# Gate epilogue of a hybrid encoder step: low halves shared by two engines, first group of turns moved behind tile 5

## The chip, the cores and the metric

The kernel runs on one core of one Trainium2 chip. The metric is the device time of one launch in microseconds (us). TensorE is called PE in the rows (PEld is its loading of weights), VectorE DVE, ScalarE ACT, GpSimd POOL, SyncE SP.

## What is computed

The reference is one layer of a streaming encoder trunk for 320 token rows (256 prompt, 64 sample): attention and a gated MLP branch, a mixture of 64 experts with one shared expert, a layer norm, and at the very end a gated addition. Only that end matters here:

```
x = layer_norm(ALPHA * x + ff, ln2_g, ln2_b)
x = x + jax.nn.sigmoid(x @ ple_w_gate) * (p @ ple_w_proj)
```

`x` has 320 rows and 1024 columns, `ple_w_gate` is 1024 x 1024.

## The kernel before

Data is kept transposed: a column of `x` lies on a partition and the 320 tokens lie along the free dimension, so the 1024 output columns are eight tiles (0 to 7) of 128 columns, and the 1024 inputs are eight chunks `k`. After the last pair of experts, from 791 us on, the kernel computes the norm and the gate.

**Two parts of a number.** Every fp32 number of the gate's product is split in a high part (a rounded copy, made by ScalarE) and a low part (original minus high part). A product takes three matmuls for each chunk: high by high, high by low, low by high. A tile's weights come in two halves of four chunks each (half 0: k 0 to 3, half 1: k 4 to 7). `high_gate` (L877, ScalarE) writes the high part of one half, 128 x 512 numbers, to the buffer `split`; the low part of it is written by `low_half` (L548, GpSimd) for tiles 2 to 7, and by `low_gate` (L1327, VectorE) for tiles 0 and 1. `split` holds two tiles, so the high part of tile t+2 waits until TensorE has used the same half of tile t (`gate_used`).

**TensorE.** `gate_chunk` (L1817) does the 24 matmuls of a tile, 322 columns each. In tile 0 they are interleaved with those of the variance (L1842). Then tiles 1 to 7 follow. Before a half, TensorE waits for its low part (`gate_low`); before tile 3 and later ones it also waits until VectorE has taken the PSUM bank of three tiles before (`gate_scaled`). `gate_turn(g)` (L1831) transposes finished tiles of a group back to rows. The groups are tiles 0 to 3, 4 to 6, and 7. Group 0 is turned after tile 4, group 1 after tile 7, group 2 last. A turn waits until VectorE has finished the last tile of its group (`yT_ready`).

**VectorE, for each tile in this order:** `scale_gate` (L1354) multiplies the product in PSUM with the reciprocal deviation and writes it to SBUF; `scale_x2` (L1357) scales the normed row; after ScalarE's sigmoid (L910) the multiplication by the projection (L1372); then the addition (L1374), which makes the tile finished (`yT_ready`). The last three read two tensors in SBUF each. Ahead of tile 0 there is a reciprocal (L1350) that waits for ScalarE's square root (L896).

**ScalarE, for each tile t in this order:** the two high parts of tile t+2 (for t from 1 to 5; those of tile 2 come ahead of the square root), the sigmoid of tile t, and, behind the sigmoid of tile 4, three copies of the turned rows of group 0 out of PSUM (`y_rows`, L902). SyncE sends rows off (L526) as soon as they are copied.

Everything here is one fixed order for each engine, written out by hand; the engines meet only through semaphores.

Of the kernel before, what the change touches and what calls it, by code (L numbers as in the profile page):

```python
# [25 lines left out]
F32 = mybir.dt.float32  # L26
# [3 lines left out]
ALU = mybir.AluOpType  # L30
# [4 lines left out]
P = 128  # L35
# [11 lines left out]
def trunk_step(nc, x_prompt, x_sample, cache_k, cache_v, p_prompt, p_sample, ln_in_g, ln_in_b, w_in,  # L47
# [5 lines left out]
    KD = D // P  # L53
# [24 lines left out]
    with ExitStack() as ctx:  # L78
        def sb(name, shape, dt=F32):
            return ctx.enter_context(nc.sbuf_tensor(name, shape, dt))  # L80

        def sem(name):
            return ctx.enter_context(nc.semaphore(name))
# [6 lines left out]
        parts = sb("parts", [P, 2 * 3 * D], F32R)  # L90
# [3 lines left out]
        split = sb("split", [P, 4, 2, 4 * P], F32R)  # L94
# [98 lines left out]
        gate_w = [ring[:, PEXP * e:PEXP * e + 4 * D].rearrange("p (k d) -> p k d", k=4) for e in range(2)]  # L193
# [163 lines left out]
        gate_scaled = sem("gate_scaled")  # L357
        yT_ready = sem("yT_ready")
        gate_high = sem("gate_high")
        gate_low = sem("gate_low")  # L360
        gate_used = sem("gate_used")
        gate_sig = sem("gate_sig")
        gate_rows = sem("gate_rows")
# [7 lines left out]
        GATE_GROUPS = ((0, 4), (4, 7), (7, 8))  # L371
        GATE_ORDER = [(t, h) for t in range(KD) for h in range(2)]
# [12 lines left out]
        def cols(t):  # L385
            return slice(P * t, P * t + ROWS[t])
# [144 lines left out]
        def _(pool):  # L531
# [13 lines left out]
            def low_half(raw, part, signal):  # L545

                part = part.rearrange("p h (k n) -> p h k n", k=4)
                pool.tensor_tensor(part[:, 1, :, :], raw, part[:, 0, :, :].bitcast(F32), ALU.subtract).then_inc(signal, 1)  # L548
# [79 lines left out]
                pool.tensor_tensor(accT[:, k, :], accT[:, k, :], sharedT[k], ALU.add).then_inc(shared_added, 1)  # L628

            for tile in range(2, KD):  # L630
                for half in range(2):
                    pool.wait_ge(gate_high, GATE_ORDER.index((tile, half)) + 1)
                    low_half(gate_w[half][:, :, P * tile:P * (tile + 1)], split[:, 2 * (tile % 2) + half, :, :], gate_low)


        @block.scalar
        def _(act):
# [32 lines left out]
            with act.Fori(0, FIRST_STEPS) as i:  # L670
                for b in range(4):
                    tile = 4 * i + b
# [26 lines left out]
            for i in range(1, 4 * (CHUNK_STEPS - FIRST_STEPS)):  # L699
                tile = FIRST_T + i  # L700
# [4 lines left out]
                if 2 <= i < 13:  # L705
                    place = min((i - 2) // 4, 2)
                    t = GROUP_ORDER[place]
# [49 lines left out]
            for o in range(KD):  # L757
                tile = OUT_T + o
# [140 lines left out]
            def y_rows(g, t):  # L899
                act.wait_ge(gate_rows, 3 * g + t + 1)  # L900
                k0, k1 = GATE_GROUPS[g]
                nc.scalar.activation(y_out[0:ROWS[t], t, P * k0:P * k1], PS[0:ROWS[t], 2 + 3 * (g % 2) + t, 0:P * (k1 - k0)], ACT.Copy)\  # L902
                    .then_inc(y_ready[t], 1)

            for tile in range(KD):
                if 1 <= tile < KD - 2:
                    for half in range(2):
                        high_gate(tile + 2, half, 2 * tile + half + 1)
                act.wait_ge(gate_scaled, tile + 1)
                nc.scalar.activation(sgT[:, tile, 0:TOK], sgT[:, tile, 0:TOK], ACT.Sigmoid, bias=sgT[:, tile, TOK:TOK + 1]).then_inc(gate_sig, 1)  # L910
                for g in range(2):
                    if tile == GATE_GROUPS[g][1]:
                        for t in range(3 - g):
                            y_rows(g, t)
            for t in range(2):
                y_rows(2, t)


        @block.vector
        def _(dve):  # L920
# [3 lines left out]
            def step(ins):  # L924

                ins.then_inc(own[0], 1)
                steps[own[0]] += 1
                return steps[own[0]]

            def after(n):  # L930
                dve.wait_ge(own[0], n)
# [198 lines left out]
            for u in range(KD):  # L1130
# [9 lines left out]
                for half in range(2):  # L1140
                    tile, bank = BRANCH_ORDER[2 * (u % 4) + half], 2 * (u % 4) + half
# [182 lines left out]
            def low_gate(tile, half):  # L1324
                parts = split[:, 2 * (tile % 2) + half, :, :].rearrange("p h (k n) -> p h k n", k=4)
                dve.wait_ge(gate_high, GATE_ORDER.index((tile, half)) + 1)
                nc.vector.tensor_tensor(parts[:, 1, :, :], gate_w[half][:, :, P * tile:P * (tile + 1)],  # L1327
                                        parts[:, 0, :, :].bitcast(F32), ALU.subtract).then_inc(gate_low, 1)

            for tile in range(2):  # L1330
                for half in range(2):
# [7 lines left out]
            def low_x2(k):  # L1339
                dve.wait_ge(x2_high, k + 1)  # L1340
                nc.vector.scalar_tensor_tensor(out=gateT[:, 1, k, 0:TOK], in0=accT[:, k, :], scalar=ln2col[:, 0, k:k + 1],  # L1341
                                               in1=gateT[:, 0, k, 0:TOK].bitcast(F32), op0=ALU.mult, op1=ALU.subtract).then_inc(x2_low, 1)

            for k in range(KD):
                nc.vector.tensor_tensor(accT[:, k, :], accT[:, k, :], PS[:, MEAN_BANK, 0:TOK], ALU.subtract).then_inc(centred_x2, 1)
                if k:
                    low_x2(k - 1)
            low_x2(KD - 1)
            dve.wait_ge(std2_ready, 1)
            after(step(nc.vector.reciprocal(rstdT[:, 0:TOK], stdT)))  # L1350

# [4 lines left out]
            def scale_x2(k):  # L1356
                return step(nc.vector.scalar_tensor_tensor(out=accT[:, k, :], in0=accT[:, k, :], scalar=ln2col[:, 0, k:k + 1], in1=rstdT[:, 0:TOK],  # L1357
                                                           op0=ALU.mult, op1=ALU.mult))
# [9 lines left out]
            for tile in range(KD):  # L1368
                scale_gate(tile)
                scaled = scale_x2(tile)  # L1370
                dve.wait_ge(gate_sig, tile + 1)
                after(step(nc.vector.tensor_tensor(sgT[:, tile, 0:TOK], sgT[:, tile, 0:TOK], pleT[:, tile, :], ALU.mult)))  # L1372
                after(scaled)
                nc.vector.scalar_tensor_tensor(out=sgT[:, tile, 0:TOK], in0=accT[:, tile, :], scalar=ln2col[:, 1, tile:tile + 1],  # L1374
                                               in1=sgT[:, tile, 0:TOK], op0=ALU.add, op1=ALU.add).then_inc(yT_ready, 1)
# [5 lines left out]
        def _(pe):  # L1381
# [440 lines left out]
            def gate_turn(g):  # L1822

                k0, k1 = GATE_GROUPS[g]
                pe.wait_ge(yT_ready, k1)
                if g == 2:
                    for t in range(3):
                        pe.wait_ge(y_ready[t], 1)
                for t in range(3):
                    for j in range(k0, k1):  # L1830
                        ins = pe.transpose(PS[0:ROWS[t], 2 + 3 * (g % 2) + t, P * (j - k0):P * (j - k0 + 1)], sgT[:, j, cols(t)],  # L1831
                                           ident[:, :])
                    ins.then_inc(gate_rows, 1)

            pe.wait_ge(gate_low, 4)
            fill(8, 7)

            for k in range(KD):
# [5 lines left out]
            for tile in range(1, KD):  # L1844
                if tile > 2:
                    pe.wait_ge(gate_scaled, tile - 2)
                for k in range(KD):
                    if k % 4 == 0:
                        pe.wait_ge(gate_low, GATE_ORDER.index((tile, k // 4)) + 1)
                    gate_chunk(tile, k)  # L1850
                for g in range(2):
                    if tile == GATE_GROUPS[g][1]:
                        gate_turn(g)
            gate_turn(2)


# [29 lines left out]
```

## Time and profile before

| What | Value |
|---|---|
| Median of 3 runs | 842.48 us (842.07 to 842.58) |
| Profiled execution, its own time | 842.49 us |
| Its span in the trace | 840.6 us |
| TensorE busy | 815.8 us, 97% of the span |
| VectorE, ScalarE, GpSimd busy | 380.6, 271.3, 56.9 us |
| Granted TensorE clock, mean | 0.999 of 2.4 GHz |

The span is 1.9 us shorter than the time: that part lies around the traced instructions. Times in the rows count from the start of the span. A busy TensorE means that its time is filled with matmuls; what it does while another engine is late shows as idle time in front of a matmul.

### The profile page before, as it was taken

How to read it: one execution, taken by the hardware profiler on the slowest of the kernel's cores; microseconds unless marked ns; L12 is line 12 of the kernel's file. 1: busy time of each engine (PE TensorE's matmuls, PEld its weight loads, DVE VectorE, ACT ScalarE, POOL GpSimd, SP SyncE). 2: the span in 40 equal slices, each digit the busy share in tenths (PEclk: the TensorE clock that was granted, in tenths of full speed). 3: DMA queues.
4: the chain of work that ended last, by engine and by line, in shares of the span. 5: the costliest groups of instructions: out<-in, count | busy, mean ns of one | idle time of the engine just before them, and what ended most of it. 6: DMA issues, size and time to landing. Idle time of an engine off the chain costs nothing.

```text
span 840.6 us, 13492 instructions
## 1 busy us (share of the span) xinstructions
PE 815.8 (97%) x4983; PEld 563.7 (67%) x4983; DVE 380.6 (45%) x838; ACT 271.3 (32%) x508; POOL 56.9 (7%) x64
## 2 busy tenths in 40 slices
PE   4999999999989999999999999999999999999996
PEld 4999999999969555545555655654654654654696
DVE  6534487758387523413413413413413404404585
ACT  2335557754454620220220220220220220220463
POOL 1111102100002400000000000000000000000052
PEclk9999999999999999999999999999999999999999
DMA  7596525557913289999999999999999999999201
GB/s 238 161 261 193 192 87 164 162 198 280 366 60 139 101 366 382 424 383 384 424 382 381 425 383 384 424 383 381 424 384 380 424 382 385 424 382 377 118 1 63
DMA packets 66042, 249.02 MB, mean 296 GB/s; under 512 B 5856, under 2 KB 37040, under 8 KB 41440
## 3 DMA queue, kind: packets, MB, share of 16 engines
q1 hardware_dynamic: 64848, 244.70, 74.2%
q0 software_dynamic: 1152, 3.95, 1.6%
q8 instruction: 17, 0.28, 0.1%
q14 instruction: 9, 0.07, 0.0%
q10 hardware_dynamic: 16, 0.02, 0.0%
HBM read 245.62 MB, written 3.03 MB: 296 GB/s over the span
## 4 chain that ended last, share of the span: by engine, by line
PE 88%; DVE 7%; DMA 2%; SPq 1%; ACT 1%; issue 0%; PEldq 0%; ACTq 0%
PE PS L1694 26%; PE PS L1420 20%; PE PS L1710 13%; PE PS L1724 9%; PE PS L1663 9%; PE PS L1817 2%; DMA weight_ring<-in_w_in_dram 1%; PE PS L1703 1%; DMA expert_ring<-in_ln_in_b_dram 1%; PE PS L1671 1%; DVE expert_ring L1374 1%; DVE xs L950 1%; PE PS L1385 1%; DVE parts L1254 1%; PE PS L1392 1%; PE PS L1812 1%
## 5 line engine op out<-in xcount | busy, mean ns | idle before, releaser
L1694 PE MATMUL PS<-expert_ring,z 128*64 128x512 f32 x1024 | 223.9, 594 | 0.0
L1420 PE MATMUL PS<-parts,split 128*128 128x320 f32 x1344 | 200.0, 310 | 1.7 <-PEq L1410 1.1
L1420 PEld LDWEIGHTS PS<-parts,split 128*128 128x128 f32 x1344 | 197.2, 188 | 3.1 <-issue 1.9
L1694 PEld LDWEIGHTS PS<-expert_ring,z 128*64 128x64 f32 x1024 | 71.9, 137 | 138.6 <-issue 138.2
L1710 PE MATMUL PS<-expert_ring,z 128*64 128x512 f32 x512 | 114.0, 596 | 0.0
L1294 DVE TENSOR_TENSOR split<-PS,split 128x512 fp32r<-128x512 f32 x64 | 44.3, 691 | 140.3 <-ACT split L846 139.8
L986 DVE TENSOR_TENSOR split<-weight_ring,split 128x512 fp32r<-128x512 f32 x106 | 76.1, 735 | 68.6 <-ACT split L656 68.5
L832 ACT ACTIVATE z<-PS 128x256 f32<-128x256 f32 x32 | 12.3, 383 | 272.9 <-PE PS L1694 272.9
L656 ACT ACTIVATE split<-weight_ring 128x512 fp32r<-128x512 f32 x112 | 69.2, 629 | 95.3 <-PE PS L1420 82.1
L1281 DVE SCALAR_TENSOR_TENSOR z<-PS,z 128x256 f32<-128x256 f32 x32 | 15.5, 484 | 182.9 <-ACT z L832 182.9
L1663 PEld LDWEIGHTS PS<-marks,parts 128*128 128x128 f32 x640 | 78.7, 191 | 14.0 <-issue 13.8
L1663 PE MATMUL PS<-marks,parts 128*128 128x256 f32 x640 | 85.0, 287 | 0.0
L1724 PEld LDWEIGHTS PS<-marks,split 128*128 128x128 f32 x512 | 75.1, 188 | 14.1 <-issue 13.0
L1724 PE MATMUL PS<-marks,split 128*128 128x320 f32 x512 | 80.4, 314 | 0.0
L1710 PEld LDWEIGHTS PS<-expert_ring,z 128*64 128x64 f32 x512 | 34.8, 136 | 65.3 <-issue 64.9
L846 ACT ACTIVATE split<-PS 128x512 fp32r<-128x512 f32 x64 | 38.2, 597 | 79.2 <-PE PS L1710 79.2
L1298 DVE TENSOR_TENSOR z<-z,PS 128x320 f32<-128x320 f32 x128 | 54.3, 482 | 11.7 <-PE PS L1724 10.1
L817 ACT ACTIVATE z<-PS 128x512 f32<-128x512 f32 x64 | 38.2, 597 | 47.8 <-PE PS L1663 47.8
L548 POOL TENSOR_TENSOR split<-expert_ring,split 128x512 fp32r<-128x512 f32 x12 | 16.8, 1416 | 521.6 <-ACT split L877 521.6
L1817 PE MATMUL PS<-parts,split 128*128 128x322 f32 x192 | 32.2, 321 | 0.0
L1817 PEld LDWEIGHTS PS<-parts,split 128*128 128x128 f32 x192 | 29.1, 189 | 1.5 <-DVE parts L1341 0.2
L1235 DVE TENSOR_TENSOR marks<-z 128x256 fp32r<-128x256 f32 x51 | 18.6, 420 | 6.5 <-PE PS L1663 6.0
(237 smaller groups left out, 549.0 us busy)
## 6 DMA issues: line engine op xcount, KB each, us to landing
expert_ring<-in_exp_w_dram SPq DMA_DIRECT2D x192, 1024.0 KB, 10.1
weight_ring<-in_w_in_dram SPq DMA_DIRECT2D x36, 512.0 KB, 4.5
weight_ring<-in_w_out_dram SPq DMA_DIRECT2D x8, 512.0 KB, 4.6
expert_ring<-in_ple_w_gate_dram SPq DMA_DIRECT2D x2, 2048.0 KB, 11.9
weight_ring<-in_w_branch_b_dram SPq DMA_DIRECT2D x4, 512.0 KB, 4.2
weight_ring<-in_w_branch_a_dram SPq DMA_DIRECT2D x4, 512.0 KB, 5.2
weight_ring<-in_shared_w_dram SPq DMA_DIRECT2D x4, 512.0 KB, 7.2
xs<-in_x_prompt_dram SPq DMA_DIRECT2D x2, 512.0 KB, 4.1
```

What stands on the lines that cost most here:

```text
L656: nc.scalar.activation(split[:, 2 * (place % 2) + half, 0, :].rearrange("p (k n) -> p k n", k=4), raw, ACT.Copy)\
L817: nc.scalar.activation(xgT[:, 2 * g:2 * g + 2, :].rearrange("p k s -> p (k s)"), PS[:, g % 2, :], ACT.Copy)\
L846: nc.scalar.activation(ysplit[:, j, 0, 512 * half:512 * half + 512], PS[:, 5 + half, :], ACT.Copy)\
L986: nc.vector.tensor_tensor(parts[:, 1, :, :], raw, parts[:, 0, :, :].bitcast(F32), ALU.subtract).then_inc(w_low, 1)
L1294: nc.vector.tensor_tensor(ysplit[:, j, 1, c], PS[:, 5 + half, :], ysplit[:, j, 0, c].bitcast(F32), ALU.subtract).then_inc(y_low, 1)
L1298: nc.vector.tensor_tensor(accT[:, q, :], accT[:, q, :], PS[:, SCAT_BANK[q], 0:TOK], ALU.add)\
L1420: ins = pe.matmul(out, w[:, wp, :], xT[:, xp, k0 + k, :], start=(start and k == 0 and (wp, xp) == (0, 0)), stop=(stop and k == 3 and wp == 1))
L1663: ins = pe.matmul(PS[:, g % 2, 256 * k:256 * k + 256], xrows[:, part, t, 2 * g + k, :], pick[:, t, :], start=(t == 0 and part == 0), stop= ...
L1694: ins = pe.matmul(PS[c, 2 + j, :], xgT[:, k, P * j + 64 * e:P * j + 64 * e + 64], w13(j, e, k), start=(k == 0), stop=(k == KD - 1))
L1710: ins = pe.matmul(PS[c, 5 + half, :], hidT[:, j, k, c], w2(j, e, k, half), start=(k == 0), stop=(k == 1))
L1724: ins = pe.matmul(PS[:, SCAT_BANK[q], 0:TOK], ysplit[:, j, part, P * q:P * (q + 1)], scat[:, j, 0:TOK], start=(j == 0 and part == 0), stop ...
L1817: ins = pe.matmul(PS[:, GATE_BANK[tile], 0:GT], w[:, wp, :], gateT[:, xp, k, :], start=(k == 0 and (wp, xp) == (0, 0)), stop=(k == KD - 1 ...
```

## The change

The low halves of tiles 2 to 7 are now shared. GpSimd makes those of half 0, six in place of twelve. VectorE makes those of half 1: tile 2's ahead of the reciprocal, those of tiles 3 to 7 between `scale_x2` and the multiplication of tiles 1 to 5. `gate_low` becomes two semaphores, one for each half (the four low halves of tiles 0 and 1, all VectorE's, count on the second). TensorE turns group 0 behind tile 5, not tile 4, and ScalarE copies these rows out behind the sigmoid of tile 5. Group 1 is still turned after tile 7.

```diff
         gate_high = sem("gate_high")
-        gate_low = sem("gate_low")
+        gate_low = [sem(f"gate_low{h}") for h in range(2)]
...
             for tile in range(2, KD):
-                for half in range(2):
-                    pool.wait_ge(gate_high, GATE_ORDER.index((tile, half)) + 1)
-                    low_half(gate_w[half][:, :, P * tile:P * (tile + 1)], split[:, 2 * (tile % 2) + half, :, :], gate_low)
+                pool.wait_ge(gate_high, GATE_ORDER.index((tile, 0)) + 1)
+                low_half(gate_w[0][:, :, P * tile:P * (tile + 1)], split[:, 2 * (tile % 2), :, :], gate_low[0])
...
                 act.wait_ge(gate_scaled, tile + 1)
                 nc.scalar.activation(sgT[:, tile, 0:TOK], sgT[:, tile, 0:TOK], ACT.Sigmoid, bias=sgT[:, tile, TOK:TOK + 1]).then_inc(gate_sig, 1)
-                for g in range(2):
-                    if tile == GATE_GROUPS[g][1]:
-                        for t in range(3 - g):
-                            y_rows(g, t)
-            for t in range(2):
-                y_rows(2, t)
+                if tile == 5:
+                    for t in range(3):
+                        y_rows(0, t)
+            for g in range(1, 3):
+                for t in range(2):
+                    y_rows(g, t)
...
-                                        parts[:, 0, :, :].bitcast(F32), ALU.subtract).then_inc(gate_low, 1)
+                                        parts[:, 0, :, :].bitcast(F32), ALU.subtract).then_inc(gate_low[half if tile > 1 else 1], 1)
...
             low_x2(KD - 1)
+            low_gate(2, 1)
             dve.wait_ge(std2_ready, 1)
...
                 scale_gate(tile)
                 scaled = scale_x2(tile)
+                if 1 <= tile < KD - 2:
+                    low_gate(tile + 2, 1)
                 dve.wait_ge(gate_sig, tile + 1)
...
-            pe.wait_ge(gate_low, 4)
+            pe.wait_ge(gate_low[1], 4)
...
                 for k in range(KD):
-                    if k % 4 == 0:
-                        pe.wait_ge(gate_low, GATE_ORDER.index((tile, k // 4)) + 1)
+                    if k % 4 == 0 and tile > 1:
+                        pe.wait_ge(gate_low[k // 4], tile - 1 if k == 0 else tile + 3)
                     gate_chunk(tile, k)
-                for g in range(2):
-                    if tile == GATE_GROUPS[g][1]:
-                        gate_turn(g)
+                if tile == 5:
+                    gate_turn(0)
+            gate_turn(1)
             gate_turn(2)
```

What stands in a row on TensorE from tile 1 on, before; 24 matmuls are a tile, L1831 are the turns:

```order
L1817 MATMUL PS<-parts,split 128x322 x96
L1831 MATMUL PS<-ident,expert_ring 128x128 x8
L1831 MATMUL PS<-ident,expert_ring 64x128 x4
L1817 MATMUL PS<-parts,split 128x322 x72
L1831 MATMUL PS<-ident,expert_ring 128x128 x6
L1831 MATMUL PS<-ident,expert_ring 64x128 x3
```

The same now (L1819 and L1833 are the same two lines of code):

```order
L1819 MATMUL PS<-parts,split 128x322 x120
L1833 MATMUL PS<-ident,expert_ring 128x128 x8
L1833 MATMUL PS<-ident,expert_ring 64x128 x4
L1819 MATMUL PS<-parts,split 128x322 x48
L1833 MATMUL PS<-ident,expert_ring 128x128 x6
L1833 MATMUL PS<-ident,expert_ring 64x128 x3
```

The twelve transposes of group 0 moved behind 24 more matmuls; nothing else changed its place on TensorE. On VectorE, from the reciprocal to the end of tile 1, before:

```order
L1350 RECIPROCAL expert_ring<-expert_ring 128x320
L1354 TENSOR_TENSOR expert_ring<-PS,expert_ring 128x322
L1357 SCALAR_TENSOR_TENSOR z<-z,ln2col,expert_ring 128x320
L1372 TENSOR_TENSOR expert_ring<-expert_ring,xs 128x320
L1374 SCALAR_TENSOR_TENSOR expert_ring<-z,ln2col,expert_ring 128x320
L1354 TENSOR_TENSOR expert_ring<-PS,expert_ring 128x322
L1357 SCALAR_TENSOR_TENSOR z<-z,ln2col,expert_ring 128x320
L1372 TENSOR_TENSOR expert_ring<-expert_ring,xs 128x320
L1374 SCALAR_TENSOR_TENSOR expert_ring<-z,ln2col,expert_ring 128x320
```

And now (L1326 is the low half, L1374 the multiplication, L1376 the addition):

```order
L1326 TENSOR_TENSOR split<-expert_ring,split 128x512
L1350 RECIPROCAL expert_ring<-expert_ring 128x320
L1354 TENSOR_TENSOR expert_ring<-PS,expert_ring 128x322
L1357 SCALAR_TENSOR_TENSOR z<-z,ln2col,expert_ring 128x320
L1374 TENSOR_TENSOR expert_ring<-expert_ring,xs 128x320
L1376 SCALAR_TENSOR_TENSOR expert_ring<-z,ln2col,expert_ring 128x320
L1354 TENSOR_TENSOR expert_ring<-PS,expert_ring 128x322
L1357 SCALAR_TENSOR_TENSOR z<-z,ln2col,expert_ring 128x320
L1326 TENSOR_TENSOR split<-expert_ring,split 128x512
L1374 TENSOR_TENSOR expert_ring<-expert_ring,xs 128x320
L1376 SCALAR_TENSOR_TENSOR expert_ring<-z,ln2col,expert_ring 128x320
```

One low half came ahead of the reciprocal, and one between `scale_x2` and the multiplication of tile 1 (and of tiles 2 to 5 likewise).

## Rows read from the trace of the kernel before

**Rows 1.** Chain that ended last: start us, us, what; from 818 us on

```profile
818.45 0.40 DVE expert_ring L1354
818.85 1.10 DVE z L1357
819.95 0.41 DVE expert_ring L1372
...
820.39 1.45 DVE expert_ring L1374
...
821.88 1.53 PE PS L1831 x12
823.41 10.69 PE PS L1817 x72
```

**Rows 2.** Timeline, TensorE: start us, us, engine, line, op, operands, count [idle before <-releaser]

```profile
805.13 14.63 PE L1817 MATMUL PS<-parts,split 128*128 128x322 f32 x96
821.88 1.53 PE L1831 MATMUL PS<-ident,expert_ring 128*128 128x128 f32 x12 [2.12 <-DVE expert_ring L1374]
823.17 10.92 PE L1817 MATMUL PS<-parts,split 128*128 128x322 f32 x72
802.74 0.31 PE L1817 MATMUL PS<-parts,split 128*128 128x322 f32 x1
```

**Rows 3.** Waits, 803 to 841 us: who waited for whom: total us, times, longest

```profile
PEld PS L1831 <- DVE expert_ring L1374: 4.0, 2, 2.4
```

**Rows 4.** Timeline, VectorE, ScalarE and GpSimd in tile 1 and the start of tile 2

```profile
811.57 0.48 DVE L1354 TENSOR_TENSOR expert_ring<-PS,expert_ring 128x322 f32<-128x322 f32 x1
811.98 1.17 DVE L1357 SCALAR_TENSOR_TENSOR z<-z,ln2col,expert_ring 128x320 f32<-128x320 f32 x1
812.09 0.56 ACT L910 ACTIVATE expert_ring<-expert_ring 128x320 f32<-128x320 f32 x1 [1.64 <-DVE expert_ring L1354]
813.07 0.48 DVE L1372 TENSOR_TENSOR expert_ring<-expert_ring,xs 128x320 f32<-128x320 f32 x1
813.25 1.45 POOL L548 TENSOR_TENSOR split<-expert_ring,split 128x512 fp32r<-128x512 f32 x1 [0.45 <-ACT split L877]
813.59 1.46 DVE L1374 SCALAR_TENSOR_TENSOR expert_ring<-z,ln2col,expert_ring 128x320 f32<-128x320 f32 x1
814.67 1.53 POOL L548 TENSOR_TENSOR split<-expert_ring,split 128x512 fp32r<-128x512 f32 x1
814.97 0.48 DVE L1354 TENSOR_TENSOR expert_ring<-PS,expert_ring 128x322 f32<-128x322 f32 x1
```

**Rows 5.** Timeline, the same operations where GpSimd and VectorE don't meet

```profile
803.61 1.28 POOL L548 TENSOR_TENSOR split<-expert_ring,split 128x512 fp32r<-128x512 f32 x1 [512.95 <-ACT split L877]
834.54 0.54 DVE L1357 SCALAR_TENSOR_TENSOR z<-z,ln2col,expert_ring 128x320 f32<-128x320 f32 x1
835.78 0.55 DVE L1374 SCALAR_TENSOR_TENSOR expert_ring<-z,ln2col,expert_ring 128x320 f32<-128x320 f32 x1
792.04 2.49 DVE L1327 TENSOR_TENSOR split<-expert_ring,split 128x512 fp32r<-128x512 f32 x4 [0.18 <-ACT split L877]
```

**Rows 6.** Timeline, ahead of the reciprocal and in tile 0

```profile
805.03 0.63 ACT L877 ACTIVATE split<-expert_ring 128x512 fp32r<-128x512 f32 x1 [1.50 <-PE PS L1817]
806.13 2.15 DVE L1350 RECIPROCAL expert_ring<-expert_ring 128x320 f32<-128x320 f32 x1 [2.90 <-ACT expert_ring L896]
809.97 1.68 DVE L1374 SCALAR_TENSOR_TENSOR expert_ring<-z,ln2col,expert_ring 128x320 f32<-128x320 f32 x1
810.01 1.29 POOL L548 TENSOR_TENSOR split<-expert_ring,split 128x512 fp32r<-128x512 f32 x1 [2.99 <-ACT split L877]
```

**Rows 7.** Timeline, tiles 3 and 4

```profile
816.65 2.95 POOL L548 TENSOR_TENSOR split<-expert_ring,split 128x512 fp32r<-128x512 f32 x2 [0.46 <-ACT split L877]
820.04 2.91 POOL L548 TENSOR_TENSOR split<-expert_ring,split 128x512 fp32r<-128x512 f32 x2 [0.44 <-ACT split L877]
822.26 0.56 ACT L910 ACTIVATE expert_ring<-expert_ring 128x320 f32<-128x320 f32 x1 [1.78 <-DVE expert_ring L1354]
```

## The prediction, made before the changed kernel ran

> **What bounds the kernel now.** I read the page's shares first: TensorE is busy for 97% of the span, so only two things can make the kernel shorter, less work on TensorE or less idle time in front of its matmuls. The change takes no matmul away. So I looked for idle time of TensorE where the change acts, with the timeline, and asked the chain of waits whether that place is on the path to the end. It is. Tiles 1 to 4 run without a gap: 96 matmuls fill 14.63 us from 805.13 [rows 2]. The last of them starts 0.31 us (its duration) before 819.76, at 819.45; one starts every (14.63 - 0.31) / 95 = 0.151 us. Then TensorE stands for 2.12 us in front of the turns of group 0 [rows 2], the weight loader for 2.4 us [rows 3], both released by VectorE's addition L1374, that of tile 3. In the chain the path goes over from TensorE to VectorE in exactly this place: VectorE's four steps of tile 3 (0.40, 1.10, 0.41, 1.45), then the turns at 821.88, then 72 matmuls without a gap [rows 1, 2]. So a microsecond of this wait is a microsecond of the time. The tail behind tile 7 (from 834.09) hangs on the last matmul and comes through unchanged.
>
> Why is VectorE late? Its steps for one tile take from 811.57 to 814.97, 3.40 us [rows 4]. Where GpSimd rests, `scale_x2` and the addition take 0.54 and 0.55 us [rows 5]; beside GpSimd's low halves they take 1.17 and 1.46 [rows 4]. Each ends soon after a GpSimd operation ends (814.67 is the start of GpSimd's second one; the addition ends at 815.05). `scale_gate`, which reads PSUM, takes 0.48 beside GpSimd as well. The Trainium skill (SBUF — State Buffer, section "SBUF: two separate sides") states this as an exclusive lock: GpSimd and a VectorE operation with two SBUF inputs share one pair of ports, and the later one waits for the whole instruction of the other.
>
> **The change part by part.**
>
> *The turns move behind tile 5.* Tile 5's first matmul no longer stands behind the wait; it can start one step after tile 4's last, at 819.60. Before, the turns started at 821.88. The start-to-start distance shrinks from 821.88 - 819.45 = 2.43 to 0.15, a gain of **2.28 us**. The bounds are the idle times shown, 2.12 and 2.4. The turns themselves cost the same anywhere: from 821.88 to 823.17, 1.29 us [rows 2]. TensorE's new schedule: tile 5 from 819.60 (second half at 821.4), turns at 823.2, tile 6 from 824.5 (second half 826.3), tile 7 from 828.1 (second half 829.9), its end at 831.8 in place of 834.09. More than about 2.4 cannot be won, since nothing then stands idle from tile 1 to tile 7. This holds if all that TensorE asks for is there at these earlier times, and for that the other part counts.
>
> *Low halves of half 1 on VectorE.* Price of one: 2.49 us for four, 0.62 each [rows 5]. Six are 3.7 us of VectorE.
> - The one ahead of the reciprocal: its high part is done at 805.03 + 0.63 = 805.66 [rows 6], so the low half takes from about 805.7 to 806.3, and the reciprocal, which started at 806.13 [rows 6], starts at 806.3. All of VectorE's later steps shift by 0.2 us.
> - The one inside a tile: after 0.41 for `scale_gate` (811.98 - 811.57) and about 0.47 for `scale_x2` (0.54 less the 0.07 by which neighbours overlap), it takes 0.62, so the multiplication starts 1.50 us behind `scale_gate`. Before, it started at 813.07 - 811.57 = 1.50, as `scale_x2` was held by GpSimd's second low half [rows 4]. That second one is gone from GpSimd. The low half fits exactly in the time that the lock took.
> - The addition: GpSimd's low half of half 0 hangs on ScalarE's high part behind the sigmoid, and starts 813.25 - 811.57 = 1.68 behind `scale_gate`. It still comes ahead of the addition (2.02 behind), which is still held until GpSimd's first operation is over. So the period of a tile stays **3.4 us**, and the share of the low halves by itself brings about nothing.
>
> Now what TensorE needs against what it gets (0.2 us of shift added). Tile 5: low half 0 is GpSimd's first of the pair that started at 816.65, done near 818.1 + 0.2 = 818.3, needed 819.6. Low half 1: VectorE at 818.45 - 0.08 + 1.5 + 0.2 = 820.1, needed 821.4. Tile 6: GpSimd from 820.04, done near 821.7, needed 824.5; VectorE one period later, 823.5, needed 826.3. Tile 7: its high part now stands directly behind the sigmoid of tile 4 (822.26 [rows 7]), as TensorE used tile 5's first half by 821.7; GpSimd is done near 825.1, needed 828.1; VectorE near 827.1, needed 829.9. Turns of group 0: tile 3's addition ends at 821.84 + 0.2 = 822.0, needed 823.2. The smallest margin is this one, 1.2 us. ScalarE's three copies of group 0 now stand behind the sigmoid of tile 5 and ahead of that of tile 6, where ScalarE waits for TensorE anyway. Their stores leave about 3 us later and end long before those of group 1. In tiles 6 and 7 VectorE again waits for TensorE, so the 0.2 us are gone before the tail.
>
> The sum against the profiled execution: 842.49 - 2.28 = **840.2 us**. Its own time is 0.01 from the median of the runs shown.
>
> **The rivals.**
>
> *A: VectorE's multiplication loses its race, and a part of the wait stays.* It starts 0.18 us ahead of GpSimd's low half (1.50 against 1.68). If my 0.47 and 0.62 are short by that much, GpSimd goes first; the multiplication then waits until about 2.96 and the addition follows it, so the period rises to about 3.8. In tile 0 a head start of 0.04 us was lost already: the addition started at 809.97, GpSimd at 810.01, and the addition took 1.68 [rows 6]. By the skill's rule in the same section the one that starts first keeps the ports; that row says that a start so little earlier does not do it, so here the row goes ahead of the rule. Cost: 0.4 us in each of tiles 1 to 3, 1.2 in all, which is just the margin at the turns: 840.2 to 840.5. A period of 4.0 would leave 0.6 of wait (840.8), one of 4.2 would leave 1.2 (841.4). A period of 4.0 or more needs a second loss in a tile, as when the low half on VectorE and GpSimd's operation push each other; nothing in the rows shows it.
>
> *B: the gain is paid back behind tile 5.* TensorE then waits for tile 7's parts, as ScalarE's high parts and VectorE's low half come in a row there. For it: ScalarE wrote these high parts only once TensorE was in tile 5. Against it: margins of 2.8 us or more. Price if the chain from the high part slipped by 4 us: 1.2 us, 841.4.
>
> *C, on the other side: VectorE becomes the bound.* With 0.62 us more in each of five tiles and still one operation held by GpSimd, the period could rise until the turns, although 3.65 + 0.15 us later in TensorE's order, wait longer than now. The end of tile 3's addition lies three periods behind the `scale_gate` of tile 1. It must come more than 1.2 + 2.28 = 3.5 us later for a loss, that is a period above 3.4 + 1.16 = 4.6. If every tile lost another whole GpSimd operation and the low half on top (1.28 + 0.62 = 1.9 a tile), the period would be 5.3 and the time 842.5 + 3 x 1.9 - 3.5 = 844.7. I see no order of starts that gives it.
>
> *D: the share is what pays.* If the addition no longer met GpSimd, the period would fall by 0.9 us; then VectorE would be even earlier. It changes nothing more in the time: TensorE's gap is closed already. 840.2 as well.
>
> **How the numbers follow.** A measurement of this kernel can tell about 0.2% from no change, 1.7 us, so faster means below 840.8. My forecast with D and the cheap side of A (839.8 to 840.7) has 0.76. The dear side of A and B (840.8 to 842.5 and up to 844.2) have 0.20. C has 0.04. The range: below, the bound of 2.4 us and the scatter of the runs of 0.3 give 839.7; above, a period of 4.2 gives 841.4. It leaves out about 0.15. Faster 0.75, same 0.21, slower 0.04.
>
> **What would show it.** Right: 120 matmuls in a row from tile 1 to 5 in about 18.2 us, no idle time in front of the turns, tile 7 ending near 831.8; `scale_x2` at 0.54 and the addition still near 1.4; VectorE's tiles every 3.4 us; twelve GpSimd operations down to six. Wrong: an idle time of TensorE in front of L1833 above 0.1 us, or in front of a half of tile 5, 6 or 7; a multiplication (now L1374) that takes over 0.6 us in tiles 1 to 4 would be rival A. If TensorE shows no gap and the time is still above 840.8, the tail has grown, and the step that failed is that it comes through unchanged.

## The result, and the profile after

| | before | changed |
|---|---|---|
| median of 9 runs each | 842.48 us | 839.00 us |
| lowest and highest | 841.38 to 843.01 | 838.11 to 840.84 |
| profiled execution: time, span | 842.49, 840.6 | 839.00, 837.3 |
| changed by before | | 0.9963, interval 0.9955 to 0.9972 |

The change makes the kernel faster by 3.5 us by the medians. The prediction was 840.2 with a range of 839.7 to 841.4, so the direction was right and the time lies 0.7 us below the range. Where the spans differ is told by two marks that both traces have: the first matmul of tile 1, and the end of the last matmul of tile 7.

| Stretch of the span | before | changed | won |
|---|---|---|---|
| start to the first matmul of tile 1 | 805.13 | 804.12 | 1.01 |
| tiles 1 to 7 on TensorE | 28.96 | 26.61 | 2.35 |
| from there to the end | 6.54 | 6.54 | 0.00 |
| around the span | 1.9 | 1.7 | 0.1 |

The last line is no scatter: in the later runs of the kernel before the time is 1.8 to 1.9 us longer than the span, in all runs of the changed kernel 1.7 to 1.8. About 0.15 us of the gain lie there, and nothing in the traces tells why.

Timeline of the changed kernel, TensorE; columns as in [rows 2], which it answers to. The first row is tiles 1 to 5, then the turns of group 0, tiles 6 and 7, the turns of group 1:

```profile
804.12 18.19 PE L1819 MATMUL PS<-parts,split 128*128 128x322 f32 x120
822.14 1.47 PE L1833 MATMUL PS<-ident,expert_ring 128*128 128x128 f32 x12
823.37 7.36 PE L1819 MATMUL PS<-parts,split 128*128 128x322 f32 x48
830.56 1.15 PE L1833 MATMUL PS<-ident,expert_ring 128*128 128x128 f32 x9
```

No row has an idle time in brackets. The 120 matmuls take 18.19 us, 0.15 each as before, the turns follow at once, and tile 7 ends at 823.37 + 7.36 = 830.73. The chain of waits (start, us, what) shows the same: where VectorE stood in [rows 1], it now runs over TensorE alone from the first tile to the last.

```profile
804.52 17.78 PE PS L1819 x120
822.30 1.31 PE PS L1833 x12
823.61 7.13 PE PS L1819 x48
830.74 0.02 issue
830.76 0.51 DVE expert_ring L1354
```

The same timeline for VectorE and GpSimd in tile 1, which answers to [rows 4]:

```profile
810.73 0.48 DVE L1354 TENSOR_TENSOR expert_ring<-PS,expert_ring 128x322 f32<-128x322 f32 x1
811.13 0.54 DVE L1357 SCALAR_TENSOR_TENSOR z<-z,ln2col,expert_ring 128x320 f32<-128x320 f32 x1
...
811.59 0.68 DVE L1326 TENSOR_TENSOR split<-expert_ring,split 128x512 fp32r<-128x512 f32 x1
...
812.19 0.48 DVE L1374 TENSOR_TENSOR expert_ring<-expert_ring,xs 128x320 f32<-128x320 f32 x1
812.41 1.42 POOL L548 TENSOR_TENSOR split<-expert_ring,split 128x512 fp32r<-128x512 f32 x1 [1.95 <-ACT split L876]
812.71 1.47 DVE L1376 SCALAR_TENSOR_TENSOR expert_ring<-z,ln2col,expert_ring 128x320 f32<-128x320 f32 x1
814.10 0.48 DVE L1354 TENSOR_TENSOR expert_ring<-PS,expert_ring 128x322 f32<-128x322 f32 x1
```

`scale_x2` (L1357) fell from 1.17 to 0.54, the low half (L1326) took its place, and the multiplication starts 812.19 - 810.73 = 1.46 behind `scale_gate`, where it was 1.50 before. GpSimd starts 1.68 behind, as before, and holds the addition (L1376) at 1.47. The period of the tile is 3.37, before 3.40. So sharing the low halves changed what VectorE does, but hardly how long it takes.

### The profile page after: what moved, and what is told of

Read it like the earlier page. It is cut to its first block, busy times and chain, and to the rows that moved or that the text cites. A ratio compares the mean times of both kernels' runs of the same rounds, so it can differ in the third digit from the quotient of the medians.

```text
span 837.3 us, 13492 instructions
## 1 busy us (share of the span) xinstructions
PE 814.1 (97%) x4983; PEld 562.3 (67%) x4983; DVE 381.5 (46%) x844; ACT 271.1 (32%) x508; POOL 48.3 (6%) x58
## 4 chain that ended last, share of the span: by engine, by line
PE 89%; DVE 6%; DMA 2%; SPq 1%; ACT 1%; issue 0%; PEldq 0%; ACTq 0%
PE PS L1696 27%; PE PS L1422 20%; PE PS L1712 13%; PE PS L1726 9%; PE PS L1665 9%; PE PS L1819 3%; DMA weight_ring<-in_w_in_dram 1%; PE PS L1705 1%; DMA expert_ring<-in_ln_in_b_dram 1%; DVE xs L949 1%; PE PS L1673 1%; DVE xs L959 1%; DVE parts L1253 1%; PE PS L1844 1%; PE PS L1814 1%; PE PS L1444 0%
## 5 line engine op out<-in xcount | busy, mean ns | idle before, releaser
L548 POOL TENSOR_TENSOR split<-expert_ring,split 128x512 fp32r<-128x512 f32 x6 | 8.2, 1373 | 526.0 <-ACT split L876 526.0
L1819 PE MATMUL PS<-parts,split 128*128 128x322 f32 x192 | 32.2, 321 | 0.0
L1819 PEld LDWEIGHTS PS<-parts,split 128*128 128x128 f32 x192 | 29.1, 189 | 1.5 <-DVE parts L1340 0.2
```

The costliest lines, as they stand in the source:

```text
L1819: ins = pe.matmul(PS[:, GATE_BANK[tile], 0:GT], w[:, wp, :], gateT[:, xp, k, :], start=(k == 0 and (wp, xp) == (0, 0)), stop=(k == KD - 1 ...
```

## The experiments

Three questions were open. Which half of the change closed the gap? Does GpSimd hold VectorE as the prediction had it, and where does VectorE's load begin to cost? And where did the 1.0 us come from that was won ahead of the gate stage, where nothing was changed? Ratios are against the kernel before, with their 95% intervals.

### The turns alone

The kernel before with this part of the change (the matching move of the copies on ScalarE included), and all twelve low halves still on GpSimd:

```diff
-                for g in range(2):
-                    if tile == GATE_GROUPS[g][1]:
-                        gate_turn(g)
-            gate_turn(2)
+                if tile == 5:
+                    gate_turn(0)
+            gate_turn(1)
+            gate_turn(2)
```

> The kernel before with one half of the change: group 0 is turned behind tile 5 and copied out behind the sigmoid of tile 5; all twelve low halves stay on GpSimd. Theory T (the turn's place alone closes TensorE's gap, the share of the low halves brings nothing): no idle time of TensorE from tile 1 to the end of tile 7, which is 26.6 us from the first matmul of tile 1 (28.96 before); the time falls by as much as with the whole change within the scatter of the start, 2.3 to 3.5 us. Rival S (the share is needed, because TensorE now asks earlier for low halves that GpSimd makes in pairs): an idle time in front of tile 6 or 7 of 0.5 us or more, and a gate stage of 27.1 us or longer. By the rows of before GpSimd ends tile 7's pair near 826.5 on before's time scale and TensorE needs the first half at 828.1 and the second at 829.9, so T expects no wait.

Measured: 839.32 us (5 runs), ratio 0.9965 (0.9952 to 0.9978). Timeline of this kernel, TensorE:

```profile
805.02 18.19 PE L1817 MATMUL PS<-parts,split 128*128 128x322 f32 x120
823.04 1.47 PE L1831 MATMUL PS<-ident,expert_ring 128*128 128x128 f32 x12
824.27 7.36 PE L1817 MATMUL PS<-parts,split 128*128 128x322 f32 x48
```

The gate stage is 824.27 + 7.36 - 805.02 = 26.61 us, that of the whole change to the hundredth. The place of the turns is the whole gain in this stage. Rival S of this run falls: GpSimd's pairs of low halves come in time even when TensorE asks earlier.

### The share of the low halves alone

The changed kernel, with the turns of group 0 and their copies behind tile 4 again:

```diff
-                if tile == 5:
+                if tile == 4:
                     gate_turn(0)
```

> The changed kernel with the other half alone: VectorE makes the low halves of half 1, but group 0 is turned behind tile 4 and copied out behind the sigmoid of tile 4, as before. Theory T: VectorE still needs 3.4 us a tile, TensorE stands in front of the turns for 2.1 to 2.4 us as before, the gate stage from tile 1 to the end of tile 7 takes 28.9 to 29.2 us, and the time is that of before within 0.7 us. Rival S: the share shortens VectorE's tile, so the wait falls to 1.5 us or less and the time by 0.6 us or more. A second theory is tested beside it: the 1 us that the whole change won ahead of the gate stage comes from the start of the program, by chance; then it can be there or not in this kernel, and shows between 16 and 20 us in the pace of TensorE's 128x128 matmuls.

Measured: 842.36 us (12 runs), ratio 1.0004 (0.9995 to 1.0012): no difference. Timeline, TensorE:

```profile
803.43 14.63 PE L1819 MATMUL PS<-parts,split 128*128 128x322 f32 x96
820.25 1.53 PE L1833 MATMUL PS<-ident,expert_ring 128*128 128x128 f32 x12 [2.20 <-DVE expert_ring L1376]
821.54 10.94 PE L1819 MATMUL PS<-parts,split 128*128 128x322 f32 x72
```

The wait is back, 2.20 us in place of 2.12, and the stage takes 29.05 us. That is VectorE's small delay ahead of its reciprocal less three slightly shorter periods. The profiled execution itself came out at a span of 839.0, although its gate stage is as long as before's: tile 1 starts at 803.43, 1.7 us earlier. So an early start comes without the gain of the turns, which is the second theory's point. The time of this kernel is 1.7 to 1.8 us longer than its span, as in the changed kernel; with the turns alone it is 1.8 to 1.9. So the 0.15 us around the span come with the share.

### GpSimd out of the gate

The kernel of the last experiment, with GpSimd's loop taken out and its low halves given to VectorE:

```diff
-            for tile in range(2, KD):
-                pool.wait_ge(gate_high, GATE_ORDER.index((tile, 0)) + 1)
-                low_half(gate_w[0][:, :, P * tile:P * (tile + 1)], split[:, 2 * (tile % 2), :, :], gate_low[0])
...
+            low_gate(2, 0)
             low_gate(2, 1)
...
+                    low_gate(tile + 2, 0)
                     low_gate(tile + 2, 1)
```

> The kernel of the run before this one, but GpSimd makes no low half of the gate: VectorE makes both halves of tiles 2 to 7. The turns stay behind tile 4, so the wait in front of them measures VectorE's tile. If GpSimd's operation is what holds VectorE's addition (1.47 us beside it, 0.55 alone), the addition falls to 0.55 everywhere, and the period of a tile is 0.41 + 0.47 + 2 x 0.62 + 0.5 + 0.47 = 3.1 us in place of 3.4 although VectorE has 0.62 us more work in it; TensorE's wait in front of the turns falls from 2.1 or 2.3 to about 1.3 us, and the time by about 0.9. If the addition is long for another reason, it stays at 1.4, the period rises to 4.0, and the wait to about 4 us, the time by 1.8.

Measured: 840.45 us (10 runs), ratio 0.9979 (0.9970 to 0.9988); by the medians 1.9 us below the kernel it was made from. Timeline, VectorE in tile 1, and TensorE:

```profile
810.51 0.48 DVE L1352 TENSOR_TENSOR expert_ring<-PS,expert_ring 128x322 f32<-128x322 f32 x1
...
813.10 0.55 DVE L1375 SCALAR_TENSOR_TENSOR expert_ring<-z,ln2col,expert_ring 128x320 f32<-128x320 f32 x1
813.56 0.49 DVE L1352 TENSOR_TENSOR expert_ring<-PS,expert_ring 128x322 f32<-128x322 f32 x1
...
819.82 1.53 PE L1832 MATMUL PS<-ident,expert_ring 128*128 128x128 f32 x12 [0.15 <-DVE expert_ring L1375]
```

VectorE has more work and is faster: the addition takes 0.55 and the period is 3.05. GpSimd's operation is what held it. The wait fell to 0.15, not to the 1.3 that was expected. The sum for it left out tile 0, whose addition was also held (1.68 in [rows 6]) and now takes 0.55; together with three periods that are 0.3 shorter this is 2.1 us, the fall that was measured (2.20 - 0.15). The gate stage is 26.99 us, 2.06 shorter, but this kernel's time is 2.2 us longer than its span, 0.4 more than in the kernel it was made from, so the runs gain a little less than the stage.

### More load on VectorE

The changed kernel with further subtractions of the low half's kind in a tile, written to unused space; their results are used by nothing:

```diff
+                for _ in range(more):
+                    nc.vector.tensor_tensor(spare.pop(0).rearrange("p (k n) -> p k n", k=4), gate_w[half][:, :, P * tile:P * (tile + 1)],
+                                            parts[:, 0, :, :].bitcast(F32), ALU.subtract)
...
-                    low_gate(tile + 2, 1)
+                    low_gate(tile + 2, 1, 1)
```

> The changed kernel with one further subtraction of 128 x 512 on VectorE in each of tiles 1 to 5, ahead of the low half and of the same kind, written to unused space: 0.61 us more of VectorE in a tile. It asks where VectorE's load begins to cost time (rivals A and C of the prediction). In the changed kernel the period of a tile is 3.37 us, and tile 3's addition ends 1.2 us ahead of the turns. If VectorE's load simply adds, the period rises by 0.61 to 4.0, three periods by 1.8, and TensorE stands 0.6 us in front of the turns. If the exclusive use of the ports decides, the second subtraction is under way when GpSimd wants to start (1.68 behind scale_gate), GpSimd starts after it and ahead of the multiplication, and that is held for a whole GpSimd operation, so the period is about 4.3, a multiplication takes 1.2 us or more, and TensorE stands 1.6 us. In both cases the share of low halves has a margin of under 0.4 us a tile on VectorE before it costs anything.

There is one run each of this kernel and the next, so the comparison is by the gate stage of the traces. Timeline, VectorE and GpSimd in tile 1, then TensorE:

```profile
811.69 0.68 DVE L1329 TENSOR_TENSOR weight_ring<-expert_ring,split 128x512 f32<-128x512 f32 x1
...
812.29 0.68 DVE L1331 TENSOR_TENSOR split<-expert_ring,split 128x512 fp32r<-128x512 f32 x1
812.51 1.62 POOL L548 TENSOR_TENSOR split<-expert_ring,split 128x512 fp32r<-128x512 f32 x1 [1.95 <-ACT split L876]
812.90 1.58 DVE L1379 TENSOR_TENSOR expert_ring<-expert_ring,xs 128x320 f32<-128x320 f32 x1
814.51 0.55 DVE L1381 SCALAR_TENSOR_TENSOR expert_ring<-z,ln2col,expert_ring 128x320 f32<-128x320 f32 x1
...
821.33 0.87 PE L1824 MATMUL PS<-parts,split 128*128 128x322 f32 x4 [0.33 <-DVE split L1331]
```

This is the mechanism of rival A: GpSimd starts at 812.51, while VectorE is in its low half. GpSimd goes next, and the multiplication behind it takes 1.58 in place of 0.48. The period is 4.15 (4.3 was expected for the exclusive ports, 4.0 for simple addition). TensorE's stands are not where they were expected. For VectorE's own low halves its weight loader waits 0.39 us in the middle of tile 4, and TensorE 0.33 us in the middle of tile 5. The gate stage takes 27.84 us, 1.2 more than that of the changed kernel. VectorE is then still late at the end: TensorE waits 0.67 us in front of the turns of group 1, and the tail takes 7.03 us where it took 6.54. Together the kernel loses 1.7 us; a stand of 1.6 was expected, but in front of the turns of group 0.

> The same with two further subtractions in each of tiles 1 to 4 (1.22 us). Simple addition: a period of 4.6 us, and TensorE stands 2.5 us in front of the turns, so that the gate stage is as long as before the change (28.96 us), which is the point from which rival C would have made the kernel slower. With the ports deciding: 4.9 us, a stand of 3.4, and a gate stage of 30.0. TensorE's wait in front of the turns is put down to VectorE's addition in both.

With two further subtractions in tiles 1 to 4 the stage takes 30.30 us (30.0 was expected), 1.3 more than before the change. Timeline, TensorE and one operation of GpSimd:

```profile
815.63 6.60 PE L1824 MATMUL PS<-parts,split 128*128 128x322 f32 x42 [1.21 <-DVE split L1331]
818.17 2.62 POOL L548 TENSOR_TENSOR split<-expert_ring,split 128x512 fp32r<-128x512 f32 x1 [3.14 <-ACT split L876]
...
824.92 2.08 PE L1824 MATMUL PS<-parts,split 128*128 128x322 f32 x12 [1.80 <-DVE split L1331]
```

The stands, 1.21 and 1.80 us, are again for VectorE's low halves and not for the turns, against the expectation. In these two kernels VectorE is the bound, as in rival C. Between no and one further subtraction in a tile its load begins to cost time, and it does so through the low halves that the change itself gave to VectorE.

### The start: the changed kernel again, and ten filling matmuls

TensorE fills the time ahead of the first transposes with matmuls of no use (`fill(8, 7)`, sixteen matmuls in the trace), to be running when `x` arrives. Timeline of the kernel before, TensorE: the filling, the first transposes, filling, the second transposes, filling:

```profile
9.62 3.75 PE L1392 MATMUL PS<-ident 128*128 128x128 f32 x16 [9.62 <-DVE vareps L946]
14.47 1.97 PE L1385 MATMUL PS<-ident,xs 128*128 128x128 f32 x8 [1.10 <-DVE xs L960]
16.23 1.49 PE L1392 MATMUL PS<-ident 128*128 128x128 f32 x6
17.51 1.79 PE L1385 MATMUL PS<-ident,xs 128*128 128x128 f32 x8
19.14 0.83 PE L1392 MATMUL PS<-ident 128*128 128x128 f32 x6
```

The same stretch of the changed kernel:

```profile
10.49 3.75 PE L1394 MATMUL PS<-ident 128*128 128x128 f32 x16 [10.49 <-DVE vareps L945]
14.64 1.81 PE L1387 MATMUL PS<-ident,xs 128*128 128x128 f32 x8 [0.40 <-DVE xs L959]
16.29 0.83 PE L1394 MATMUL PS<-ident 128*128 128x128 f32 x6
17.03 1.10 PE L1387 MATMUL PS<-ident,xs 128*128 128x128 f32 x8
```

The same six filling matmuls take 1.49 us in one and 0.83 in the other, the same eight transposes 1.79 and 1.10. The first filling at full pace starts at 19.14 in the kernel before and at 16.29 in the changed one. VectorE, which splits the transposed `x`, waits for the slow transposes: its row in the kernel before is "20.39 ... [1.26 <-ACT parts L666]", against no wait in the changed kernel. When the filling begins hangs on a load of `x` (`x_sample` in these two), when the transposes begin on another load (the second vector of the input norm, L949 or L950 in the timeline), and both vary from run to run.

The granted clock reads 1.00 for all of this stretch in both kernels, so there only the durations tell. One trace shows the clock itself, that of the kernel without GpSimd's low halves. TensorE stood for 2.02 us behind its filling, then did eight transposes at full pace (1.15 us), and then went on slowly. Timeline of that kernel, and the granted clock from 16 to 18 us, in which TensorE is busy throughout in both kernels:

```profile
15.71 1.50 PE L1393 MATMUL PS<-ident 128*128 128x128 f32 x6
```

| 16.00 to 18.00 us | matmuls | granted clock |
|---|---|---|
| no GpSimd | 10 | 0.50 |
| before | 12 | 1.00 |

The granted clock is 0.50 there, the level of 1.2 GHz, and the six filling matmuls take 1.50 us, as in the kernel before. So the slow pace is that of the lower clock, and the 1.00 in the kernel before is not to be believed for this stretch. The Trainium skill (TensorE: Matmul & The Clock Gate, section "Part 1: The HAM clock gate") states that the array has two rates, the default one at half of the other, and that the number of slow matmuls at a start varies between runs of one kernel. The factor agrees (3.75 / 16 = 0.23 us against 0.12 later), and so does the variation.

Two kernels got `fill(10, 7)` in place of `fill(8, 7)`, and the changed kernel ran once more as it is.

```diff
             pe.wait_ge(var_ready, 1)
-            fill(8, 7)
+            fill(10, 7)
```

> The changed kernel with ten filling matmuls in place of eight at the start of TensorE, ahead of the first transposes of x. Theory C (the 1 us ahead of the gate stage is the start: where TensorE stands 1.10 us between its filling matmuls and the transposes, as in the profiled run of before, it goes on at half pace, 0.23 us for a filling matmul, until about 18.8 us; where it stands 0.40 us, as in that of the changed kernel, it is at full pace, 0.13 us, from about 16.3): the gap is 0.2 us or none in every run, the full pace comes by 16.3 us, the runs scatter by less than 1 us in place of 2.7, and the median is 838.0 to 838.6. Rival: the scatter comes from elsewhere (the loads of the weights, the experts); then the median stays at 839 to 840 with the same scatter, or rises by 0.5 us as the transposes start later.

> The kernel before with ten filling matmuls in place of eight at TensorE's start and nothing else. If the start decides about 1 us (theory C), TensorE stands at most 0.8 us between filling matmuls and transposes, as in the runs whose transposes went at full pace (0.40 and 0.79 us of gap; the slow ones had 1.10, 1.68 and 2.02), the first matmul of the projection starts 10.7 us behind the landing of the norm's second vector (10.7 in the three fast starts, 11.6 to 12.1 in the slow ones), and the median is 0.7 to 1.4 us below that of before, near 841.2. If the start does not matter, the median is that of before within 0.3. The gate stage stays as it was: 28.96 us with 2.1 us of wait.

> The changed kernel once more, unaltered. Its first nine runs lay between 838.11 and 840.84, with a median 3.5 us below that of before, while its gate stage gained 2.35. If the rest is chance of the start, the median of the new runs lies between 838.3 and 840.5, about 2.4 to 3 us below before, and a start of either kind shows in the trace, with the same 26.6 us for the gate stage. If the change itself makes the start faster, the new runs are again 3.3 us or more below before and the start is again of the fast kind.

> The changed kernel with ten filling matmuls once more, on the same chip as the kernel before with ten. With the start made equal, the difference between the two is the gate stage alone: 2.35 us by the theory, so a median near 838.9 where the other has 841.2. If the change gained outside of the gate stage too, the difference is 3 us or more.

| Kernel | runs | median (lowest to highest) | ratio (interval) |
|---|---|---|---|
| changed, ten | 5 | 838.93 (838.77 to 839.52) | 0.9961 (0.9948 to 0.9973) |
| before, ten | 11 | 841.43 (840.62 to 843.37) | 0.9994 (0.9985 to 1.0003) |
| changed, again | 7 | 839.67 (838.97 to 840.70) | 0.9970 (0.9959 to 0.9981) |
| changed, ten, again | 5 | 839.08 (838.58 to 840.00) | 0.9962 (0.9949 to 0.9976) |

And the starts of all eleven traces, by the gap between filling and transposes:

| Kernel | gap | vector landed | first matmul of the projection | between | gate stage |
|---|---|---|---|---|---|
| changed, ten | 0.0 | 11.02 | 21.70 | 10.68 | 26.61 |
| changed, ten, again | 0.26 | 11.30 | 21.99 | 10.69 | 26.61 |
| changed | 0.40 | 10.85 | 21.53 | 10.68 | 26.61 |
| changed, again | 0.57 | 11.08 | 21.76 | 10.68 | 26.62 |
| before, ten | 0.64 | 10.80 | 21.48 | 10.68 | 28.95 |
| share alone | 0.79 | 10.43 | 21.12 | 10.69 | 29.05 |
| low half three times | 0.98 | 10.65 | 22.55 | 11.90 | 30.30 |
| before | 1.10 | 10.68 | 22.74 | 12.06 | 28.96 |
| low half twice | 1.43 | 10.62 | 21.82 | 11.20 | 27.84 |
| turns alone | 1.68 | 10.91 | 22.59 | 11.68 | 26.61 |
| no GpSimd | 2.02 | 10.97 | 22.52 | 11.55 | 26.99 |

Up to a gap of 0.79 us the projection starts 10.7 us behind the landing of the vector; from 0.98 on it starts 0.5 to 1.4 us later than that. In these eleven traces the gap sorts the starts in two kinds, whatever the gate stage; how much a late one loses does not follow it (12.06 at 1.10, 11.20 at 1.43). All three traces with ten filling matmuls are early, and three of the eight with eight. From the projection's first matmul to tile 1 the traces differ little: 782.39 us in the kernel before, 782.59 in the changed one, 782.31 to 782.77 over all eleven.

What the runs show of the sizes: with ten filling matmuls in both, on the same chip, the medians differ by 841.43 - 839.08 = 2.35 us. That this is the gate stage's number is in part luck: 0.15 of it lies around the span, and the runs of the two kernels scatter by 2.8 and 1.4 us. The changed kernel, run again, has 839.67, 2.9 us below before on the same chip and still 0.03 below the range of the prediction. Ten filling matmuls made the changed kernel tighter in the first set (0.75 us from lowest to highest) but hardly faster: 838.93 and 839.08 against 839.00 and 839.67. The expected 838.0 to 838.6 was not reached, and with the other set at 1.4 us of scatter a gain is not shown. For the kernel before, 1.1 us lie between the medians, and the interval of the ratio reaches over 1. So the rows show that the start differs; what the two further filling matmuls are worth is not shown.

## Why the prediction missed its range

*What bounds the kernel:* right. The 2.12 us in front of the turns were on the path, and with them gone the chain runs over TensorE.

*The turns behind tile 5:* right in kind, short by 0.07 us in size: 2.28 was given from the distance of two starts, 2.35 was measured in the stage. Nearly all of the 0.07 is in the turns, which were to cost the same anywhere: 823.37 - 822.14 = 1.23 us behind tile 5, 1.29 behind the wait. The turns alone give the same stage.

*The share brings about nothing:* right. The period came out at 3.37 for 3.4, the multiplication at 1.46 behind `scale_gate` for 1.50, GpSimd at 1.68 for 1.68; alone it measured 1.0004, with no more than the 0.15 us around the span. The margin at the turns was 822.14 - 820.92 = 1.2 us (tile 3's addition: 819.45 + 1.47), as worked out.

*The tail comes through unchanged:* right, 6.54 us in both.

*The sum against the profiled execution:* this is the step that failed. "842.49 - 2.28" takes everything ahead of the gate stage and around the span as fixed, at the value of one execution, and the range gave the scatter of the runs 0.3 us, from three runs that lay within 0.5. In the profiled executions 1.01 us were won ahead of the gate stage and 0.13 around the span, beside the 2.35 in it. The start alone moves the time by more than 0.3: up to 1.4 us by TensorE's pace at the first transposes, and 0.9 by when the vector lands. The kernel before had the latest start of the projection of all eleven traces, the changed kernel one of the early ones: 1.21 us of difference at the projection, 1.01 left at the gate. A sign of it stood in the trace of the kernel before, in the first 23 us: the transposes run at half the pace of later ones, and VectorE waits 1.26 us for them. With this wait as a term that may vanish, the lower end would have been 842.49 - 2.4 - 1.26 = 838.8 us.

For the medians this account is argued, not shown, as only one execution of each set has a trace. It was no single lucky set: all four medians with the changed gate (839.00, 839.67, and 838.93 and 839.08 with ten filling matmuls) lie below the range. The starts seen cannot be all of the scatter either: the kernel before had the latest start of the eleven in an execution whose time is just its median, and its runs go up to 843.99.

*Rival A* did not come, but its mechanism is real: one further subtraction on VectorE (0.6 us) brings it, with a period of 4.15. *Rival C* is real as well, though its price was worked out at the wrong place. It had a loss begin at a period of 4.6, at the turns; with two further subtractions the periods are 4.6 to 4.7, and the stage is already 1.3 us longer than before, as TensorE waits for VectorE's low halves in the middle of a tile first. *Rival D* is what taking GpSimd out altogether gives: a period of 3.05, which paid in the kernel with the turns behind tile 4; behind tile 5 TensorE has no idle time left for it to take away. *Rival B* did not show: no stand in tiles 6 and 7.

One thing stays open. Four of the first nine runs of the changed kernel lie at 838.1 to 838.4, and none of its seven later ones below 838.97. Whether anything in the changed program makes an early start more frequent, or this is the loads' chance, the runs don't settle; both starts come with the same code ahead of the gate (share alone at a gap of 0.79, low half twice at 1.43). Neither trace of the program of before with eight filling matmuls (before, turns alone) has an early start, and whether the first nine runs were on the chip of the later seven is not known.

## What to carry to other kernels

When an in-order engine waits in front of cheap work (here twelve transposes) that nobody needs yet, put the work behind the next block of ready work: the wait of 2.1 us was gone without making anything faster. Ask of each part of a change by itself whether it moves the engine that is late; here half of the change moved nothing, since a held operation was merely replaced by one that fills the same time. And before a profiled execution is used as the base of a sum, read how its start went against other executions: a gain of 2 us cannot be told to better than the scatter of the start, here about 1 us.

## What the runs showed that had not been expected

An operation of VectorE with two inputs in SBUF that starts 0.04 us ahead of GpSimd's still loses: the addition of tile 0 starts at 809.12 and GpSimd at 809.16 in the changed kernel, and the addition takes 1.68 us, as in [rows 6] and in the traces with one and two further subtractions. The Trainium skill (SBUF — State Buffer, section "SBUF: two separate sides") gives the ports to the one that starts first; by the trace's start times this did not hold at 0.04 us, and did hold at 0.22 (812.19 against 812.41), so the recorded start is not the moment that decides.

GpSimd can be held as well: with two further subtractions one of its low halves (818.17) took 2.62 us in place of 1.28. VectorE's low half at 818.55 and its multiplication at 819.15 took their usual 0.68 and 0.48 meanwhile, and only its addition was held (1.46). In the three other tiles of this kernel GpSimd started as far ahead of VectorE's low half (0.38 to 0.39 us), and there the low half was held (1.75 to 1.78 us). What decides between the two cases the traces don't show.

Taking work off GpSimd and giving all of it to VectorE made VectorE's tile shorter, 3.05 us for 3.37, although it had 0.6 us more to do in it. And up to about 19 us TensorE ran at half pace in the kernel before while the granted clock read 1.00; only the durations of equal matmuls told it, until one other trace showed the same durations at a clock of 0.50.
